# Router logits in four column groups, and one expert search for two token streams

### Which function is being tuned?

```python
def expert_choice_ffn(h, w_router, w_gate, w_up, w_down):
    B, n, D = h.shape
    cap = EC_CAPACITY_FACTOR * n // N_EXPERTS          # 64 for x, 32 for ctx
    logits = jnp.einsum('bnd,de->bne', h, w_router).astype(jnp.float32)
    aff = jax.nn.softmax(logits, axis=-1)
    g, idx = lax.top_k(aff.transpose(0, 2, 1), cap)
    xs = jax.vmap(lambda hb, ib: hb[ib])(h, idx)
    a = jnp.einsum('becd,edf->becf', xs, w_gate)
    u = jnp.einsum('becd,edf->becf', xs, w_up)
    y = jnp.einsum('becf,efd->becd', jax.nn.silu(a) * u, w_down)
    y = y * g[..., None].astype(y.dtype)
    return jax.vmap(lambda yb, ib: jnp.zeros((n, D), yb.dtype).at[ib.reshape(-1)].add(yb.reshape(-1, D)))(y, idx)
```

### Which lines change?

The logits of a stream are computed per chunk of 128 tokens, each into 32 partitions of its own (32 weight columns at a time: a layer's 16 and the 16 that follow them in memory, whose results are not read). They are copied out as one 128- or 64-partition tile and turned by one transpose per stream. The affinities are turned by matmuls against the identity, those of the context onto partitions 32 to 47 of the same tile as those of x (its unused half is filled with -1). One search of eight rounds runs over 48 partitions in layer 0 and over 16 in layer 1; after the fourth round the context's results are copied for the transpose, which TensorE now does first for the context.

```diff
@@ ScalarE, logits out of the bank
-                    act.activation(AT[:, a0:a0 + n], b[0:NE, 0:n], ACT.Copy).then_inc(me.freed((i, "lgT"), j), 1)
+                    g = 32 * SET[s]["tc"]
+                    act.activation(LT[0:g, j, :], b[0:g, 0:P], ACT.Copy).then_inc(me.freed((i, "lgT"), j), 1)
@@ VectorE
+                if i == 0:
+                    v.memset(AT, -1.0).then_inc(me.stepped(), 1)
+                    v.memset(FIND[0][2][32:64, :, :], 0.0).then_inc(me.stepped(), 1)
...
-                v.tensor_copy(LG[:, 0:na, :], b[:, 0:na * NE].rearrange("p (a b) -> p a b", a=na)).then_inc(
+                v.tensor_copy(LG[:, 0:na, :], b[:, 0:na * 32].rearrange("p (a b) -> p a b", a=na)[:, :, 0:NE]).then_inc(
...
-                    if j == 0:
-                        for j2, s2 in enumerate(sets):
-                            a2, n2 = SET[s2]["at"], SET[s2]["tok"]
-                            dve.wait_ge(*me.full((i, "aT"), j2))
-                            b = me.bank((i, "aT"), j2)
-                            v.tensor_copy(AT[:, a2:a2 + n2], b[0:NE, 0:n2]).then_inc(me.freed((i, "aT"), j2), 1)
+                    dve.wait_ge(*me.full((i, "aT"), j))
+                    b, r, n = me.bank((i, "aT"), j), slice(32 * j, 32 * j + NE), SET[s]["tok"]
+                    v.tensor_copy(AT[r, 0:n], b[r, 0:n]).then_inc(me.freed((i, "aT"), j), 1)
+                for j, s in enumerate(sets):
                     dve.wait_ge(*me.read((i, "aT"), j))
-                    for r in range(cap // 8):
-                        c0 = j * CAPX + 8 * r
-                        top = TOPV[:, c0:c0 + 8]
-                        v.max(top, aff).then_inc(me.stepped(), 1)
+                both = slice(0, 48 if i == 0 else NE)
+
+                def repeat(j, s):
+
+                    o, r = SET[s], slice(32 * j, 32 * j + NE)
+                    for k, src in ((0, TOPI), (1, TOPV)):
+                        last = v.tensor_copy(TOPR[r, k, :].rearrange("p (q c) -> p q c", c=o["n"]),
+                                             src[r, 0:o["n"]].unsqueeze(1).to_broadcast([NE, o["parts"], o["n"]]))
+                    last.then_inc(S["a_ready"], 1)
+
+                for r in range(CAPX // 8):
+                    top, aff = TOPV[both, 8 * r:8 * r + 8], AT[both, :]
+                    v.max(top, aff).then_inc(me.stepped(), 1)
+                    dve.wait_ge(*me.steps())
+                    v.max_index(TOPI[both, 8 * r:8 * r + 8], top, aff).then_inc(me.stepped(), 1)
+                    dve.wait_ge(*me.steps())
+                    if i == 0 and r == CAPC // 8 - 1:
+                        repeat(1, "c")
+                    if r < CAPX // 8 - 1:
+                        v.match_replace(aff, top, aff, -1.0).then_inc(me.stepped(), 1)
                         dve.wait_ge(*me.steps())
...
+                repeat(0, "x")
+                for j, s in enumerate(sets):
                     dve.wait_ge(*me.full((i, "idx"), s))
@@ TensorE
-                        last = mm(b[0:NE, 0:n], wr[:, i, kc, :], HT[:, kc, a0:a0 + n], kc == 0, kc == DC - 1)
+                        for k in range(SET[s]["tc"]):
+                            last = mm(b[32 * k:32 * k + 32, 0:P], wr_all[:, (i * DC + kc) * NE:(i * DC + kc + 2) * NE], HT[:, kc, a0 + k * P:a0 + (k + 1) * P],
+                                      kc == 0, kc == DC - 1)
...
-                for k in range(na):
-                    last = nc.tensor.transpose(b[:, k * NE:(k + 1) * NE], AT[:, k * P:(k + 1) * P],
-                                               ident[0:NE, 0:NE])
+                for j, s in enumerate(sets):
+                    g = 32 * SET[s]["tc"]
+                    last = nc.tensor.transpose(b[:, P * j:P * j + g], LT[0:g, j, :], ident[0:g, 0:g])
...
-                        last = nc.tensor.transpose(b[0:NE, k * P:(k + 1) * P], LG[:, o["t0"] + k, :], ident[:, :])
+                        c0 = (o["t0"] + k) * NE
+                        last = mm(b[32 * j:NE + 48 * j, k * P:(k + 1) * P], LGF[i][:, c0:c0 + (1 + j) * NE], ident[:, :], True, True)
...
-                for j, s in enumerate(sets):
+                for j, s in reversed(list(enumerate(sets))):
                     pe.wait_ge(*me.next("a_ready"))
...
                     for k in range(2):
-                        last = nc.tensor.transpose(b[:, k * NE:(k + 1) * NE], TOPR[:, 2 * k + j, :], ident[0:NE, 0:NE])
+                        last = nc.tensor.transpose(b[:, 32 * k:32 * k + (1 + j) * NE], TOPR[r, k, :], ident[r, r])
```

More of the change, by code:

```diff
@@ L396, in build @@
         wp = sb("wp", [P, LAYERS, 2, 64])
-        wr = sb("wr", [P, LAYERS, DC, NE])
+        wr_all = sb("wr", [P, (LAYERS * DC + 1) * NE])
+        wr = wr_all[:, 0:LAYERS * DC * NE].rearrange("p (l k n) -> p l k n", l=LAYERS, k=DC)
         pcol = sb("pcol", [P, NPAR])
@@ L586, in build @@
             LAY.append((wv(a_tok, AC if a_tok == 9216 else TC, D), wv(a_lg, AC, NE),
-                        W[:, a_lg + 96:a_lg + 96 + 3 * AC].rearrange("p (a b) -> p a b", a=3), W[0:NE, a_at:a_at + A]))
+                        W[:, a_lg + 96:a_lg + 96 + 3 * AC].rearrange("p (a b) -> p a b", a=3),
+                        (wv(a_at, 2, P), W[0:48, a_at + 2 * P:a_at + 2 * P + T])))
         ht_flat = HT[:, :, :].rearrange("p c t -> p (c t)")
@@ L602, in build @@
         assert at + T <= 18432, at
+        LGF = (W[:, 16384:16384 + 7 * NE], W[:, 18688:18688 + 7 * NE])
         FIND = []
@@ L605, in build @@
             two = lambda k: W[:, at + 768 + 32 * k:at + 800 + 32 * k]
-            FIND.append((W[0:NE, at:at + CAPX + CAPC], W[0:NE, at + 128:at + 128 + CAPX + CAPC].bitcast(mybir.dt.uint32),
-                         W[0:NE, at + 256:at + 256 + 4 * P].rearrange("p (a c) -> p a c", a=4),
+            FIND.append((W[0:48, at:at + CAPX], W[0:48, at + 128:at + 128 + CAPX].bitcast(mybir.dt.uint32),
+                         W[0:64, at + 256:at + 256 + 2 * P].rearrange("p (a c) -> p a c", a=2),
                          two(0).bitcast(mybir.dt.uint32).rearrange("p (a e) -> p a e", a=2),
@@ L983, in _ @@
                 sets = SETS[i]
-                HTOK, LG, L1, AT = LAY[i]
+                HTOK, LG, L1, (LT, AT) = LAY[i]
                 hx = lambda c: HT[:, c, 0:T]
@@ L1127, in _ @@
             v.memset(ones[:, :], 1.0).then_inc(me.stepped(), 1)
+            v.memset(wr_all[:, LAYERS * DC * NE:], 0.0).then_inc(me.stepped(), 1)
             dve.wait_ge(*me.steps())
@@ L1673, in _ @@
                 for j, s in enumerate(sets):
-                    o = SET[s]
-                    a0, n, cap = o["at"], o["tok"], o["n"]
-                    aff = AT[:, a0:a0 + n]
-                    if j == 0:
-                        for j2, s2 in enumerate(sets):
-                            a2, n2 = SET[s2]["at"], SET[s2]["tok"]
-                            dve.wait_ge(*me.full((i, "aT"), j2))
-                            b = me.bank((i, "aT"), j2)
-                            v.tensor_copy(AT[:, a2:a2 + n2], b[0:NE, 0:n2]).then_inc(me.freed((i, "aT"), j2), 1)
@@ L1683, in _ @@
-                    dve.wait_ge(*me.read((i, "aT"), j))
-                    for r in range(cap // 8):
-                        c0 = j * CAPX + 8 * r
-                        top = TOPV[:, c0:c0 + 8]
-                        v.max(top, aff).then_inc(me.stepped(), 1)
-                        dve.wait_ge(*me.steps())
[L1689 to L1698, removed]
+                    dve.wait_ge(*me.full((i, "aT"), j))
+                    b, r, n = me.bank((i, "aT"), j), slice(32 * j, 32 * j + NE), SET[s]["tok"]
@@ L1699, in _ @@
+                repeat(0, "x")
+                for j, s in enumerate(sets):
                     dve.wait_ge(*me.full((i, "idx"), s))
                     b = me.bank((i, "idx"), s)
-                    v.tensor_scalar(IDX[:, j, :], b[:, 0:NE], float(o["parts"]), iota[:, CAPX + j:CAPX + j + 1],
+                    v.tensor_scalar(IDX[:, j, :], b[:, 0:NE], float(SET[s]["parts"]), iota[:, CAPX + j:CAPX + j + 1],
                                     ALU.mult, ALU.add).then_inc(me.stepped(), 1)
@@ L1704, in _ @@
                         v.tensor_copy(TOK[:, j, :], b[:, 0:NE]).then_inc(me.stepped(), 1)
-                    v.tensor_copy(GATE[:, j, :], b[:, NE:2 * NE]).then_inc(me.freed((i, "idx"), s), 1)
+                    v.tensor_copy(GATE[:, j, :], b[:, 32:32 + NE]).then_inc(me.freed((i, "idx"), s), 1)
                     dve.wait_ge(*me.read((i, "idx"), s))
@@ L2288, in _ @@
                     b = me.bank((i, "idx"), s)
+                    r = slice(32 * j, NE + 48 * j)
                     for k in range(2):
-                        last = nc.tensor.transpose(b[:, k * NE:(k + 1) * NE], TOPR[:, 2 * k + j, :], ident[0:NE, 0:NE])
+                        last = nc.tensor.transpose(b[:, 32 * k:32 * k + (1 + j) * NE], TOPR[r, k, :], ident[r, r])
                     last.then_inc(me.fills((i, "idx"), s), 1)
```

### Where does the old version spend its time?

One profiled execution on the slowest core, in us unless ns is written; L12 is line 12 of the kernel. 1 busy time (PEld: TensorE's weight loads), 2 busy tenths in 40 slices (PEclk: granted clock), 3 DMA queues, 4 the chain that ended last, 5 costly groups with the idle time before them and its releaser, 6 DMA issues.

```text
span 2746.3 us, 31076 instructions
## 1 busy us (share of the span) xinstructions
PE 2566.9 (93%) x12762; PEld 1318.9 (48%) x12762; DVE 962.3 (35%) x1862; ACT 457.3 (17%) x965; POOL 127.5 (5%) x131
## 2 busy tenths in 40 slices
PE   7999999999999999998969999999799968998888
PEld 3544444458886446755534444444456533332222
DVE  5544554656677731273230000000225341111112
ACT  2131212020010020142221111111212321111110
POOL 1000000000000000000011111111000000000000
PEclk9999999999999999999989999999899988999999
DMA  8732333433444741010249999999511058999998
GB/s 312 259 98 95 100 123 122 143 111 108 126 136 172 306 168 39 31 62 16 98 171 400 404 403 402 399 401 401 183 62 62 19 205 346 420 421 421 421 421 359
DMA packets 158886, 614.27 MB, mean 224 GB/s; under 512 B 12944, under 2 KB 81168, under 8 KB 100368
## 3 DMA queue, kind: packets, MB, share of 16 engines
q1 hardware_dynamic: 144624, 574.52, 54.2%
q0 software_dynamic: 12720, 34.71, 4.1%
q10 hardware_dynamic: 1456, 3.86, 0.4%
HBM read 599.39 MB, written 19.42 MB: 225 GB/s over the span
## 4 chain that ended last, share of the span: by engine, by line
PE 31%; issue 15%; SPq 10%; DMA 7%; DVE 4%; ACT 1%; POOL 0%; ACTq 0%; POOLq 0%; DVEq 0%
PE ps L1758 30%; SPq L622 10%; DMA expert_sums_x<-W 6%; DVE stat L1296 1%; DMA W<-in_w_down 1%; ACT W L882 1%; DVE W L1689 1%; DVE W L1687 0%; DVE W L1692 0%; PE ps L2357 0%; DMA W<-h_rows_x,W 0%; DVE XC L1459 0%; DVE stat L1300 0%; PE ps L1882 0%; POOL W L790 0%
## 5 line engine op out<-in xcount | busy, mean ns | idle before, releaser
L1758 PE MATMUL ps<-W 128*32 128x256 f32 (+8 forms) x3416 | 688.8, 480 | 31.3 <-ACT W L895 7.5
L1758 PE MATMUL ps<-HT,ring 128*128 128x512 f32 (+1 forms) x1776 | 641.6, 521 | 17.6 <-DMA ring<-in_w_in 6.7
L1758 PEld LDWEIGHTS ps<-W 128*32 128x32 f32 (+4 forms) x3416 | 330.2, 145 | 354.7 <-issue 267.4
L1758 PEld LDWEIGHTS ps<-HT,ring 128*128 128x128 f32 x1776 | 339.9, 192 | 308.8 <-issue 284.7
L1758 PE MATMUL ps<-ring,W 128*32 128x256 f32 (+2 forms) x2976 | 428.6, 487 | 16.5 <-ACT W L1071 4.5
L1758 PE MATMUL ps<-W,ring 128*128 128x512 f32 (+3 forms) x912 | 360.3, 553 | 5.1 <-DVE W L1365 4.1
L1758 PEld LDWEIGHTS ps<-ring,W 128*32 128x32 f32 (+2 forms) x2976 | 160.7, 125 | 273.3 <-issue 217.4
L1139 DVE CUSTOM_DVE_ANT_0 prods<-ring,cond,pcol 128x1024 f32<-128x1024 f32 x208 | 266.9, 1283 | 45.0 <-DMA ring<-in_ada_w 21.8
L1758 PEld LDWEIGHTS ps<-W,ring 128*128 128x128 f32 (+2 forms) x912 | 169.3, 186 | 190.9 <-issue 186.4
L1758 PE MATMUL ps<-HT,W 128*64 128x512 f32 (+2 forms) x1232 | 196.5, 474 | 8.9 <-ACT W L1071 3.5
L1717 DVE TENSOR_TENSOR W<-ps,W 128x512 f32<-128x512 f32 (+1 forms) x32 | 17.9, 558 | 509.8 <-PE ps L1758 509.8
(11 more groups left out here) (210 smaller groups left out, 1358.3 us busy)
## 6 DMA issues: line engine op xcount, KB each, us to landing
ring<-in_w_gate SPq DMA_DIRECT2D x99, 1024.0 KB, 8.1
ring<-in_w_up SPq DMA_DIRECT2D x67, 1024.0 KB, 12.9
W<-in_w_up SPq DMA_DIRECT2D x60, 1024.0 KB, 17.9
W<-in_w_down SPq DMA_DIRECT2D x60, 1024.0 KB, 15.0
ring<-in_ada_w SPq DMA_DIRECT2D x48, 1024.0 KB, 5.0
HT<-in_w_down SPq DMA_DIRECT2D x44, 1024.0 KB, 17.5
ring<-in_w_down SPq DMA_DIRECT2D x35, 1024.0 KB, 26.0
ring<-in_w_in SPq DMA_DIRECT2D x30, 1024.0 KB, 7.6
```

The source lines that it names most:

```text
L1758: ins = nc.tensor.matmul(o, l, r, start=start, stop=stop)
```

### How long did it take before?

| what | value |
|---|---|
| time, median of 3 (lowest to highest) | 2744.58 us (2743.81 to 2747.57) |
| the profiled execution: time, span | 2748.09 us, 2746.3 us |
| busy: PE, DVE, ACT, POOL | 2566.9, 962.3, 457.3, 127.5 us |
| DMA share, GB/s: 1600 to 1900 us (expert loop, layer 0) | 1.02, 402 |
| DMA share, GB/s: 2400 to 2500 us (expert loop, layer 1) | 1.01, 421 |
| granted clock: 1390 to 1410 us, 2250 to 2270 us (the searches) | 0.50 |
| granted clock: 1370 to 1380 us, 2230 to 2240 us (the logits) | 1.00, 0.83 |

### What happened to the run time?

About level: a run takes 0.33% less time than it did.

| what | before | changed kernel |
|---|---|---|
| time, median of 12 (lowest to highest) | 2746.69 us (2742.26 to 2750.93) | 2737.46 us (2734.49 to 2739.70) |
| profiled execution, span | 2746.3 us | 2734.6 us |

The ratio is 0.9967, with a 95% interval of 0.9959 to 0.9975: 9.2 us less, where 8.7 were forecast (2737.5 against 2736). The two profiled spans differ by 11.7 us. Part of that lies elsewhere: layer 0's first chunk of h, ahead of anything that the change touches in that layer, already comes 1.09 us sooner (1364.98 and 1363.89). So the two traces are compared from a mark of their own in each layer, VectorE's first SCALAR_TENSOR_TENSOR on an image chunk of h.

The account below looks back on a forecast made before the run. The prediction took serial pieces delaying each expert loop's first product, which frees a weight slot, as the bound. Layer 0's 5.4 us and layer 1's 3.3 sum to 8.7, taking 2744.6 to about 2736 us, range 2731.5 to 2741.5.

Parts of the forecast that it names:

- 5.4 and 3.3 were forecast: Expert loops' first products: layer 0's starts 5.4 us earlier with logits and search together; layer 1 passes on 3.3 us.
- The loops run at full DMA share, so an earlier first product moves the end: Both expert loops: what counts is how much earlier each loop's first product can free a weight slot.
- Layer 0's logits, 2.5 us saved: Layer 0: overlapping column groups let logits follow the arrival of h, ending near 1374.6 instead of 1377.1, 2.5 us saved.
- the way to a loss that was named: Both layers: column groups do not overlap, weight loads are added, logits lengthen some 5 us each, about 2747; slower 0.04.
- The merged search, priced at a repeat of 0.4 us and 0.3 for turning the affinities by matmuls: Layer 0: context rounds vanish into the eight image rounds, costing a 0.4 us repeat; matmuls turning affinities cost 0.3 us.
- The prediction had the image gather land near 1406.2 us: Layer 0: the image gather, landing only near 1406.2, becomes the limit, so the first product starts near then.
- Layer 1's 4 us up to the search: Layer 1: logits fall from 8.66 to about 5 us, limited by arrival; with a shorter copy out, about 4 us.
- The give-back was taken as 0.3 us: Each layer: the matmuls that turn the affinities give back 0.3 us.
- Layer 1 loses 0.7 us where the gather meets the prefetch: Layer 1: row stores and gather meet the weight prefetch, so its 4 us pass on incompletely, counted as 3.3.

### Why was the prediction right, and where its steps missed?

**The main cause of the 9.2 us** (ratio 0.9967, 0.9959 to 0.9975) is that both expert loops start sooner. Each loop waits for the gathered rows of h before its first product, and its weight stream stalls until that product frees slots. While layer 0's first products ran the DMA share was 0.01 before and 0.00 in the changed kernel. Layer 0's first product starts 5.68 us sooner after its first chunk of h, layer 1's 2.81 us, 8.5 in sum, where 5.4 and 3.3 were forecast; at the first weight request behind it the gains are 6.29 and 2.81 us, 9.1 in sum. Two independent pieces bring it: with the column-group logits alone the kernel took 2740.2 us, 6.3 less than before; with the merged search alone 2743.0, 3.5 less. Layer 0's share is shown by a delay (next paragraph). Layer 1's share rests on the traces: from its first chunk of h to the end of the program the changed kernel took 511.4 us, the one before 515.1.

**"The loops run at full DMA share, so an earlier first product moves the end": shown for layer 0.** Twelve memsets on VectorE behind the search made layer 0's first product 7.77 us later and the load behind its loop 7.20 us later, and the kernel took 2745.3 us, 7.9 more than the changed one.

**Layer 0's logits, 2.5 us saved: right.** They end 9.80 us after the first chunk instead of 12.13, 2.33 less. A chunk's eight instructions of 128 columns took 0.42 us in four column groups, against 0.87 at the rate per column of the kernel before, and as the logits started TensorE waited 0.23 us for ScalarE's bias between chunks. So the way to a loss that was named, column groups that do not overlap, did not happen. The Trainium skill (TensorE: Matmul & The Clock Gate, Part 3: Packing small matmuls) has small-M products in distinct column groups run concurrently, 2.38 times as fast for three of them with 512 columns; the trace agrees in kind, with about 2.1 times for four with 128 columns.

**The merged search, priced at a repeat of 0.4 us and 0.3 for turning the affinities by matmuls: under-priced, and made up for by a misread row.** With the merged search alone, the image gather was issued 1.22 us later than before, not 0.7. Of that 0.73 comes ahead of the search (which starts 17.64 us after the first chunk instead of 16.91: the affinities are turned by matmuls, and the search has to wait for the context's copy too) and 0.5 inside it, with the context's repeat. The other error went the opposite way. The prediction had the image gather land near 1406.2 us, 4.8 after its issue at 1401.42. In the trace it landed 3.5 us after its issue, near 1404.9. TensorE started on its rows only at 1406.80, because the kernel has it transpose the context's indices first, and for those it waited until 1406.48. Two rows of the timeline before, and one of its DMA view from 1395 to 1420 us (three image gathers, median us from issue to landing):

```profile
1406.48 0.39 PE L2290 MATMUL ps<-ident,W 16*128 16x16 f32 x2 [6.34 <-DVE W L1695]
1406.80 1.11 PE L1764 MATMUL ps<-ident,W 128*128 128x128 f32 x4
...
W<-h_rows_x,W POOLq DMA_INDIRECT x3, 3.3
```

In the changed kernel, with nothing in the way, TensorE started on the gathered rows 3.55 us after the issue. So that 5.4 us were forecast and 5.68 measured is in part luck: two errors cancel.

**Layer 1's 4 us up to the search: this is the step that failed in size.** The logits did end 3.48 us sooner and the copy out shrank by 0.31 us (it is 128x128, not the 64x128 of the prediction). But the search starts only 1.45 us sooner (13.22 us after the first chunk instead of 14.67). The give-back was taken as 0.3 us, all from the turn of the affinities; most of it was the clock, a term that the sum did not have. The granted clock fell to 0.50 in both kernels around the start of the logits. Before, it was back at 1.00 within them; in the changed kernel it stayed at 0.50, and the 16 transposes that follow took 3.62 us instead of 1.97, the turn 1.37 instead of 0.61. It is the new logits that bring this: the transposes took 3.62 us with them alone and 1.96 with the merged search alone. With filler matmuls ahead of and between the chunks the clock stayed at 1.00, the transposes took 1.91 us and the turn 1.05. So the clock is the cause of the 1.65 us in the transposes and of 0.3 in the turn, and the other 0.44 of the turn is the matmuls that replaced its transposes. The same fillers delayed the logits by 2.24 us, and the kernel took 2738.6 us, no gain. The Trainium skill (TensorE: Matmul & The Clock Gate, section HAM oscillation — how this bites in real kernels) warns of idle stretches that throttle the next burst. Here more than such stretches was at work: with fillers in the long waits alone the clock stood at 1.00 as the logits began and fell within them, where TensorE worked 0.42 us and waited 0.23 in turn. Which property of the logits keeps the clock down is open.

**"Layer 1 loses 0.7 us where the gather meets the prefetch": not borne out.** From the gather's issue to TensorE's start on its rows took 7.45 us before and 6.08 in the changed kernel, which turned 1.45 us at the search into 2.81 at the first product. All of it is the transfer: the gather landed 7.4 and 6.0 us after its issue, where layer 0's took 3.5. The kernel before has that meeting with the prefetch as well; its DMA share was 1.01 in the 2 us behind the issue. In the seven traced kernels it took between 6.07 and 8.00 us, in no order with how early the search ended. It is scatter of about 2 us that the forecast's 0.7 cannot be told from, and what sets it was not tried. So layer 1's 2.81 us against 3.3 forecast is luck in part too: 1.37 us of it come from this one pair of traces.

### What carries over to other kernels?

Before a loop that is bound by its weight stream, add up the one chain that leads to its first product and shorten that: a microsecond of it was nearly a microsecond of the kernel in layer 0, and the two pieces of the change added up (6.3 and 3.5 us apart, 9.2 together). Cutting a dense stretch of TensorE work into short pieces that wait for another engine saves the stretch, but price what TensorE does next at half the clock as well, as layer 1 shows; in layer 0, where the context's chunks came in between, the clock was back in time. A row that shows when an engine started on data is the time of landing only where the row says that it waited for those data.

### What did the runs show of the hardware that was not expected?

- VectorE's search instructions took their time by the elements of a row, not by the number of rows: MAX8 took 0.69 us on 48x512, 0.68 on 16x512 and 0.42 on 16x256, FIND_INDEX8 0.68, 0.67 and 0.41.
- The granted clock fell to 0.50 while TensorE worked in bursts of 0.42 us every 0.66 us, from 1.00 when the bursts began (layer 1's logits with fillers only ahead of them); 128x128 float32 transposes took 123 ns each at 1.00 (1.97 us for 16) and 226 ns at 0.50 (3.62 us).
- Filler matmuls of 128 columns over the whole array between column-group products held the clock at 1.00, but cost 0.34 us per chunk for two of them, as the chunks' spacing went from 0.66 to 1.00 us.
